# Weighting and adding all eight gathered expert rows with TensorE

### What is the reference?

```python
wts = jnp.take_along_axis(scores, idx, axis=-1)
wts = wts / wts.sum(-1, keepdims=True) * ROUTE_SCALE      # 8 shares of a token
...
y = yb.reshape(n_slots, d) * slot_w[:, None].astype(h.dtype)
routed = jnp.zeros((n_tok + 1, d), h.dtype).at[slot_tok].add(y)[:n_tok]
shared = (jax.nn.silu(h @ s_gate) * (h @ s_up)) @ s_down
return routed + shared
```

### What does the change do?

The diagonals and the products cover all eight rows of a tile (`TOP_K` is 8), and VectorE's three sums are gone, with their semaphore. Every gather into a used buffer now waits for TensorE. VectorE still adds the PSUM sums to `acc`, after all eight rows of the tile.

```diff
-    depth, n, vec, by_pe = 16, routing.tok_tiles, vectors.buf, 5
+    depth, n, vec = 16, routing.tok_tiles, vectors.buf
...
-        diagonal = st.sbuf("diagonal", [P, n, by_pe, P])
+        diagonal = st.sbuf("diagonal", [P, n, TOP_K, P])
...
         def _(pe):
             for t in range(n):
-                for k in range(by_pe):
+                for k in range(TOP_K):
                     g = t * TOP_K + k
                     pe.wait_ge(gathered[g % depth], 16 * (g // depth + 1))
-                    pe.wait_ge(diagonals, t * by_pe + k + 1)
+                    pe.wait_ge(diagonals, t * TOP_K + k + 1)
                     for half in range(2):
                         last = nc.tensor.matmul(psum[:, 2 * t + half, :], diagonal[:, t, k, :], rows[:, g % depth, half * BANK:(half + 1) * BANK],
-                                                start=k == 0, stop=k == by_pe - 1)
+                                                start=k == 0, stop=k == TOP_K - 1)
                     last.then_inc(taken, 1)
...
                 if g >= depth:
-                    t, k = (g - depth) // TOP_K, (g - depth) % TOP_K
-                    if k < by_pe:
-                        pool.wait_ge(taken, t * by_pe + k + 1)
-                    else:
-                        pool.wait_ge(added, t * (TOP_K - by_pe) + k - by_pe + 1)
+                    pool.wait_ge(taken, g - depth + 1)
...
             for t in range(n):
-                for k in range(by_pe):
+                for k in range(TOP_K):
                     nc.scalar.activation(diagonal[:, t, k, :], ident[:], ACT.Copy, scale=routing.share[:, t, k:k + 1]).then_inc(diagonals, 1)
...
-            def sums(t):
-                for k in range(by_pe, TOP_K):
-                    g, done = t * TOP_K + k, t * (TOP_K - by_pe) + k - by_pe
-                    dve.wait_ge(gathered[g % depth], 16 * (g // depth + 1))
-                    if done >= 1:
-                        dve.wait_ge(added, done)
-                    v.scalar_tensor_tensor(acc[:, t, :], rows[:, g % depth, :], routing.share[:, t, k:k + 1], acc[:, t, :],
-                                           ALU.mult, ALU.add).then_inc(added, 1)
-
             def residual(t):
                 halves = acc[:, t, :].rearrange("p (h n) -> p h n", h=2)
-                dve.wait_ge(added, (TOP_K - by_pe) * (t + 1))
-                dve.wait_ge(taken, by_pe * (t + 1))
+                dve.wait_ge(taken, TOP_K * (t + 1))
                 then(v.tensor_tensor(halves, halves, sums_of(t), ALU.add))
...
             for t in range(n):
-                sums(t)
                 if t >= 1:
                     factors(t - 1)
                 residual(t)
```

More of the change, by code:

```diff
@@ L2990, in combine_norm_stage @@
         gathered = [st.sem(f"gathered{i}") for i in range(depth)]
-        added, varied, rooted, placed, normed, scaled, chain_sem, shifted = (
-            st.sem(k) for k in ("added", "varied", "rooted", "placed", "normed", "scaled", "chain", "shifted"))
-        diagonal = st.sbuf("diagonal", [P, n, by_pe, P])
+        varied, rooted, placed, normed, scaled, chain_sem, shifted = (
+            st.sem(k) for k in ("varied", "rooted", "placed", "normed", "scaled", "chain", "shifted"))
+        diagonal = st.sbuf("diagonal", [P, n, TOP_K, P])
         diagonals, taken = st.sem("diagonals"), st.sem("taken")
```

### Where does the old version spend its time?

The page is one execution under the profiler, slowest core; times in us unless marked ns, Lnnn a source line. Parts: engine busy times, 40 slices in busy tenths (PEclk is TensorE's granted clock), DMA queues, the critical chain, the costliest instruction groups (busy, mean ns, idle before and its releaser), DMA issues. The chain is left out here.

```text
span 2956.1 us, 42600 instructions
## 1 busy us (share of the span) xinstructions
PE 2688.9 (91%) x16734; PEld 1810.2 (61%) x16734; DVE 1313.3 (44%) x2273; ACT 930.4 (31%) x1501; POOL 159.4 (5%) x143
## 2 busy tenths in 40 slices
PE   6889899999996799899989869999899999899998
PEld 5667443344342486455544448878558888797687
DVE  3455422211112735422212146659647666546664
ACT  2153111111111223111111125437435554434553
POOL 0100101221002210000000000000100000000000
PEclk9999999999998899899999989999999999999999
DMA  9835999999987534489999975433235445253352
GB/s 372 330 136 234 360 425 425 376 374 419 422 365 313 230 114 193 193 335 419 409 424 424 424 306 213 156 120 143 114 135 224 195 157 196 116 182 143 129 205 78
DMA packets 112214, 778.22 MB, mean 263 GB/s; under 512 B 28392, under 2 KB 30152, under 8 KB 59688
## 3 DMA queue, kind: packets, MB, share of 16 engines
q1 hardware_dynamic: 90936, 717.37, 60.2%
q0 software_dynamic: 12432, 35.75, 3.1%
q10 hardware_dynamic: 8672, 22.71, 2.0%
HBM read 738.97 MB, written 42.63 MB: 264 GB/s over the span
## 5 line engine op out<-in xcount | busy, mean ns | idle before, releaser
L3463 PE MATMUL psum<-second_x_both,hybrid_ffn_up_hi 128*128 128x512 f32 x704 | 247.9, 395 | 0.3 <-DVE second_x_both L3266 0.3
L1775 PE MATMUL psum<-experts_ahead_ring_up,ln_ahead_ln_vec 128*64 128x512 f32 x1056 | 235.4, 598 | 0.0
L3465 PE MATMUL psum<-second_x_both,hybrid_ffn_up_lo 128*128 128x256 f32 x704 | 197.7, 281 | 0.0
L2141 DVE TENSOR_TENSOR experts_gated<-experts_silu,psum 128x256 f32<-128x256 f32 (+1 forms) x57 | 21.3, 374 | 312.9 <-ACT experts_silu L1926 312.9
L1775 PEld LDWEIGHTS psum<-experts_ahead_ring_up,ln_ahead_ln_vec 128*64 128x64 f32 x1056 | 73.3, 137 | 138.4 <-issue 137.7
L3463 PEld LDWEIGHTS psum<-second_x_both,hybrid_ffn_up_hi 128*128 128x128 f32 x704 | 133.3, 189 | 30.0 <-issue 0.5
L1801 PE MATMUL psum<-experts_ahead_ring_down,experts_gated_t 128*64 128x512 f32 x528 | 127.7, 628 | 21.8 <-issue 20.9
L3465 PEld LDWEIGHTS psum<-second_x_both,hybrid_ffn_up_lo 128*128 128x128 f32 x704 | 133.4, 190 | 0.7
L3463 PE MATMUL psum<-second_x_both,ffn_first_ffn_up_hi 128*128 128x512 f32 x352 | 124.3, 395 | 4.9 <-DVE second_x_both L3137 4.9
L3463 PE MATMUL psum<-second_x_both,ffn_last_ffn_up_hi 128*128 128x512 f32 x352 | 123.9, 394 | 0.3 <-DVE second_x_both L3266 0.3
L3594 DVE TENSOR_TENSOR hybrid_ffn_up_lo<-kept_ring_up,hybrid_ffn_up_hi 128x4096 fp32r<-128x4096 f32 x20 | 88.5, 4425 | 56.9 <-ACT hybrid_ffn_up_hi L3533 56.9
(11 more groups left out here) (778 smaller groups left out, 6203.2 us busy)
## 6 DMA issues: line engine op xcount, KB each, us to landing
experts_ahead_ring_up<-in_experts SPq DMA_DIRECT2D x65, 2048.0 KB, 22.0
kept_ring_up<-in_ffn SPq DMA_DIRECT2D x44, 2048.0 KB, 9.3
moe_ring_up<-in_experts SPq DMA_DIRECT2D x43, 2048.0 KB, 23.4
experts_ahead_ring_down<-in_experts SPq DMA_DIRECT2D x65, 1024.0 KB, 15.1
kept_ring_up<-in_experts SPq DMA_DIRECT2D x22, 2048.0 KB, 20.3
kept_ring_down<-in_ffn SPq DMA_DIRECT2D x44, 1024.0 KB, 4.9
moe_ring_down<-in_experts SPq DMA_DIRECT2D x33, 1024.0 KB, 16.0
kept_ring_down<-in_experts SPq DMA_DIRECT2D x32, 1024.0 KB, 16.0
```

Of the source, the lines that this page charges most:

```text
L1775: last = nc.tensor.matmul(psum[64 * e:64 * e + 64, bank, :], x[:, k, 64 * e:64 * e + 64], w[:, k, :, :].rearrange("p a n -> p (a n)"), sta ...
L2141: v.tensor_tensor(gated[:, 0:width], silu[:, 0:width], psum[:, UP + j % 2, width:2 * width], ALU.mult).then_inc(gates, 1)
L3463: nc.tensor.matmul(psum[:, 2 * m + kind, :], b.up_hi[j][:, k, at], x_both[:, k, :, :].rearrange("p a n -> p (a n)"), start=k == 0, stop=False)
L3465: last = nc.tensor.matmul(psum[:, 2 * m + kind, 0:LAT], b.up_lo[j][:, k, at], x_both[:, k, 0, :], start=False, stop=k == KD - 1)
```

### How fast was the old version?

| | |
|---|---|
| median of 3 runs | 2958.32 us (2953.58 to 2959.11) |
| profiled execution | 2957.9 us, span 2956.1 us |
| TensorE busy, whole span | 2688.9 us (91%) |
| VectorE busy, whole span | 1313.3 us (44%) |
| combining stage in the trace | first gather issued at 935.18 us, next stage's first TensorE load at 1004.86 us |
| VectorE sums of the stage | 12, median 1284 ns |
| 940 to 980 us, DMA busy share | 1.01 to 1.03 in each 10 us |

### Faster or slower?

New time over old: 1.0014, so close to no change.

The change makes the kernel slightly slower: the median is 2961.79 us (20 runs) against 2957.6 us (20 runs), ratio 1.0014 with a 95% interval of 1.0008 to 1.002, that is +4.1 us (+2.4 to +5.9). The profiled executions hide it: their spans are 2956.1 us before and 2956.0 us after. All ratios here are of fast runs alone, so one run of 5777.85 us of the changed kernel and one of 9440.5 us of the kernel with fp32r products stand in none. Since stages start at other moments in each execution, times inside the stage are counted here from ScalarE's first diagonal, at 934.49 us before and 931.25 us after.

What follows compares the result with a forecast made beforehand. TensorE, at 1.72 us a row against arrivals every 1.3 us, was to bound the combining stage. The residual's +5.7 us, with an unchanged 5.5 us VectorE tail and nothing absorbed later, gave 2964.0 us, between 2959.5 and 2968.5.

Steps and rivals of the forecast that it cites:

- TensorE falls behind the gathers: Combining stage, tiles 1 to 3: rows arrive every 1.3 us, TensorE needs 1.72 us each; residual of tile 3 +5.7 us.
- The ring and the gathers: Combining stage: ring doesn't hold gathers back; the last goes at 979.86 and needs row 15 taken, about 972.5.
- The clock in tiles 0 and 1: TensorE in tile 1: a low clock start would add about 1.7 us; more likely three added rows keep it up.
- The tail and what lies behind the stage: Six closing passes, 4.28 us at the low clock, may give back up to 1.6 us; behind the stage the shift stays.
- The other side: Closing passes keep the clock up, later stages' weight waits absorb the rest: 2958 us; within 0.2% had chance 0.45.
- the likeliest case: Whole kernel: residual of tile 3 comes 5.7 us later and the shift stays, for 2964.0 us.

### Why the prediction held on the time, and which of its steps did not

**The main cause: TensorE falls behind the gathers.** Eight rows of a tile are 32 passes, 13.8 us on TensorE at the full clock, and the gathers bring a tile in 10.5 us (in the kernel before, TensorE took up the first rows of tiles 1, 2 and 3 at 958.71, 969.07 and 979.72 us). From the first row of tile 1 TensorE worked 41.47 us without a pause, ended 12.1 us after the last gather had landed, and VectorE could start the last tile's residual (the addition of the products' sums) only at 66.24 us into the stage, counted from ScalarE's first diagonal, instead of 60.26 (means of two and three traces): +6.0 us. The prediction said this with +5.7 us and the end of TensorE at 65.6 us (its own factors, 24 rows of 1.72 us from 958.71, give 0.1 us less); it was 66.30 and 66.09. That the backlog is the cause of this delay, and not the last tile's rows or their place, is shown by the halves of the change. With only the last tile given wholly to TensorE the residual started at 59.55 us and the whole was not slower (ratio 0.9992). With only the first three so given, TensorE ended at 61.24 us and the residual started at 65.44, though the whole moved by just +0.9 us with an interval up to +3.8. With all eight rows on TensorE, but as fp32r products of one pass in place of two, the residual started at 56.10 us and the kernel was 6.8 us faster than the one before.

**The ring and the gathers: right.** The prediction said that the ring would not hold the gathers back. By the issue of the next stage's weights, which waits for it, the last landing stood at 54.13, 54.31 and 54.63 us in three traces of the kernel before and at 54.19 and 54.79 us in two of the changed one, there 12.1 and 11.3 us ahead of TensorE's end.

**The clock in tiles 0 and 1: right.** It held it more likely that the three added rows would keep the clock up than that 1.7 us would come on top. The gap ahead of tile 1 shrank from 6.22 to 0.42 us, and the granted clock of the third 10 us of the stage rose from 0.66 to 1.00.

**The tail and what lies behind the stage: the step that failed.** The prediction took the six closing passes of the kernel before, which keep TensorE busy ahead of the next stage, as 4.28 us "at the low clock", allowed the clock up to 1.6 us back in the stage's tail but left it out of its 2964.0 us, gave it nothing beyond, and said that the shift stays behind the stage. The reading of the 4.28 us was wrong: in that trace the granted clock over them was 0.68, and the clock rose within them. Against it the changed kernel gained nothing (4.43 and 4.28 us). Two further traces of the kernel before showed that its only trace had been the odd one out: in both the six closing passes ran at 1.2 GHz throughout, 5.46 us, after 11.2 and 11.8 us of idleness. With the change the idle time ahead of them is 5.68 us. The low clock goes on into the next stage, the attention's projections, which took 127.95 us in both of those traces and 126.32 us in both of the changed kernel. By means, the change gives back 0.7 us in the tail (10.99 to 10.29 us) and 1.1 us in the next stage (127.46 to 126.32 us). So +6.0 - 0.7 - 1.1 = +4.2 us, and measured were +4.1 us (ratio 1.0014, interval 1.0008 to 1.002). That the two agree so closely is partly luck. The sum rests on three traces of before and two of after, and one of the three had the short tail at 11.74 us of idleness too: against that form of the kernel before the three stretches are 6.0 us longer with the change, against the other form 3.2 us. How often each comes, and whether the change is what brings the short one, is not settled. The sum also takes the time ahead of the stage as equal, which the traces cannot show (932.9 us before and 929.2 after, by means). That a low clock, and not VectorE's share of the work or the idle time alone, goes with the long form is borne out by the kernel with fp32r products: only 5.67 us of idleness, but a granted clock of 0.50 through the whole stage, and it too had 5.46 us and 127.81 us. The Trainium skill says in "TensorE: Matmul & The Clock Gate", "What's actually happening", that the clock takes one of two rates by how busy TensorE has recently been; these traces agree on the two rates, with 0.43 us between weight loads at the one and 0.85 us at the other. What decides between them is less plain here: in a 10 us stretch of that kernel TensorE was busy for 9.51 us and the granted clock stayed at 0.50.

**The other side: not seen.** The prediction's way to no loss at all was that the closing passes run at the full clock and waits for weights in later stages absorb the rest. The passes took 4.28 us or more in all the traces, and with the same short tail the next stage took 126.47 us before and 126.32 us after, so it absorbed almost nothing.

**The forecast.** 2964.0 us stood against 2961.79 measured, inside 2959.5 to 2968.5. The half of the chances that was put on slower by over 0.2% did not come in: the ratio is within 0.2%, on the slow side. The difference is the 1.1 us of the next stage and the tail's 0.7 us, which the likeliest case did not count, less 0.3 us by which the residual was later than forecast, and 0.7 us by which the median that it started from (2958.32 us, three runs) stood above that of twenty runs (2957.6 us).

**Equal spans in the first pair of traces.** The profiled executions of before and after differ by 0.1 us, though the stretch from the stage's start through the next stage (up to the weight load that the attention behind it issues) is 6.15 us longer (196.87 to 203.02). The part ahead of the stage, whose code is the same, took 934.49 and 931.25 us, and what follows the attention's load 1824.74 and 1821.73 us; 6.15 - 3.24 - 3.01 is -0.1. In the other traces the first part lay anywhere from 927.12 to 934.81 us, that of the kernel before itself at 929.37 and 934.81, and the last part at 1824.9 to 1825.2. What makes these parts vary was not looked into. So one pair of spans could not have told this change from none.

**What stays open.** With fp32r products the three stretches sum to 3.4 us less than the mean of before (195.30 against 198.71), and the measured gain is 6.8 us (3.8 to 9.8); with only the first three tiles changed they sum to 3.8 us more, and 0.9 us was measured, with the interval's end at 3.8. With only the last tile changed the two agree, 2.3 us less and 2.4 us less. Each rests on one trace; what makes up the difference was not tried.

### What carries over to other kernels?

Divide reductions of arriving data by pace: an engine that takes 1.73 us for what arrives every 1.3 us is a bottleneck however idle it looked before, and its backlog adds up over the tiles, while here the last tile alone could go to it wholly, as the engine that it relieved would have ended no sooner. Look also at passes that only keep an engine busy: here they ended 2.5 to 3.7 us after the norm and set the start of the next stage; what it would take without them was not tried. When a change fills gaps of TensorE, count the clock on both sides, and in the stage behind as well. Take two or three traces of the kernel before when the expected shift is a few microseconds, and compare stretches between fixed events, not spans.

### What did the runs show of the hardware that was not expected?

- TensorE's clock at a stage's end is worth more than the stage shows: in the traces in which the closing passes ran at 1.2 GHz throughout they took 0.8 to 1.2 us more (5.46 us against 4.28 to 4.67), and the stage behind 1.3 to 1.6 us more.
- With fp32r products, two passes a row and most rows waited for, the stream left TensorE at 1.2 GHz for the whole stage (granted clock 0.50 in each 10 us of its first 60 us), where in the changed kernel, with four passes a row, it was at 0.98 in the second 10 us and at 1.00 from then on to the last row. So half the passes did not halve a row: behind the last landing it was 1.29 us to the residual, where a row of four passes at the full clock takes 1.73 us.
- VectorE's three sums of the last tile took 5.95 us beside an addition of GpSimd and 4.06 us without one; single sums took up to 3.17 us instead of 1.28, and the GpSimd addition 3.31 us instead of 2.35. The Trainium skill says in "SBUF — State Buffer", "SBUF: two separate sides", that of a VectorE operation with two SBUF inputs and one of GpSimd that reads SBUF, whichever starts first keeps a shared port pair from the other for the whole instruction. The traces agree: the addition that started 0.16 us behind the first sum took 0.96 us longer, and in the second trace of the kernel before it ended at 987.06 and the third sum started at 988.24, about the time of one sum later. With all sums gone from VectorE both of GpSimd's additions took 2.35 us.
